# Delta rule: output additions placed behind the next step's first level, the turned matrix copied by ScalarE, a straight third step

### What is the reference?

```python
def gdn_chunked(q, k, v, g, beta, s0, emit):          # chunks of 64 tokens, 4 heads of 64
    ...
    gcum = jnp.cumsum(gc, axis=-1)
    decay = jnp.exp(jnp.where(tri, gcum[..., :, None] - gcum[..., None, :], NEG))
    kb = kc * bc[..., None]
    lmat = jnp.where(strict, jnp.einsum('nbhid,nbhjd->nbhij', kb, kc) * decay, 0.0)
    tmat = lax.linalg.triangular_solve(eye + lmat, eye, left_side=True, lower=True)
    u = tmat @ (vc * bc[..., None])
    w = tmat @ (kb * jnp.exp(gcum)[..., None])
    k_dec = kc * jnp.exp(gcum[..., -1:] - gcum)[..., None]
    attn = jnp.einsum('nbhid,nbhjd->nbhij', qc, kc) * decay
    q_dec = qc * jnp.exp(gcum)[..., None]

    def step(state, xs_c):
        u_new = u_c - jnp.einsum('bhcd,bhde->bhce', w_c, state)
        s_new = state * gl[..., None, None] + jnp.einsum('bhcd,bhce->bhde', kd_c, u_new)
        o = jnp.einsum('bhcd,bhde->bhce', qd_c, state) + jnp.einsum('bhij,bhje->bhie', a_c, u_new)
        return s_new, o
```

### Which lines change?

VectorE no longer adds a step's outputs at the step's end, but in the next step, behind the updates of the first level; the wait of TensorE on these additions moves from the step's opening to the product that overwrites their bank. The turned matrix `LT` is copied by ScalarE. `T` gets a ready signal of its own, ahead of `TT`, so that the first level's first product waits for `T` and `LT` and its second for `TT`. GpSimd and VectorE drop waits on the additions. Step 2 is written out ahead of the loop, which keeps six iterations.

```diff
--- before.py
+++ after.py
@@ -1471,9 +1471,9 @@
     un = st.sb("un", [P, 4, C])
 
     names = ("gathered scaled dg_ready gj_ready e_in e_ready kq_turned kq_ready gram_ready "
-             "l_ready at_ready lt_turned t_next x_prod x_ready tt_prod t_ready").split()
+             "l_ready at_ready lt_turned lt_ready t_first t_next x_prod x_ready tt_prod t_ready").split()
     (gathered, scaled, dg_ready, gj_ready, e_in, e_ready, kq_turned, kq_ready, gram_ready,
-     l_ready, at_ready, lt_turned, t_next, x_prod, x_ready, tt_prod, t_ready) = ([st.sem(f"{n}{d}") for d in D2] for n in names)
+     l_ready, at_ready, lt_turned, lt_ready, t_first, t_next, x_prod, x_ready, tt_prod, t_ready) = ([st.sem(f"{n}{d}") for d in D2] for n in names)
 
     names = ("att_turned att_ready qd_turned qdt_ready u_prod u_ready w_prod w_ready kd_ready glz_ready s_reset "
              "ws_prod un_ready s_ready o_prod o_taken waits_met vec_step").split()
@@ -1491,8 +1491,9 @@
         prepare(0, tiles_of(0))
         body(0, 1, tiles_of(1))
         body(1, 2, tiles_of(2))
-        with eng.Fori(0, NTL - 1) as i:
-            body(i + 2, i + 3, (i + 1, NTL - 2 - i))
+        body(2, 3, tiles_of(3))
+        with eng.Fori(0, NTL - 2) as i:
+            body(i + 3, i + 4, (i + 2, NTL - 3 - i))
         body(STEPS - 1, None, None)
 
     def slot(b, half):
@@ -1586,23 +1587,28 @@
                     unit(d, LTP, of(L), eye).then_inc(lt_turned[d], 1)
 
             def levels(s):
-                if not (isinstance(s, int) and s == 0):
-                    wait_step(o_taken, s)
                 for d in D2:
                     wait_step(at_ready[d], s + 1)
                     mm = by_z(d, ATT, of(At), eye)
                 mm.then_inc(att_turned, 1)
                 for lv in range(LEVELS):
                     for d in D2:
-                        wait_step(t_next[d], s * LEVELS + lv + 1)
+                        if lv == 0:
+                            wait_step(t_first[d], s + 1)
+                            wait_step(lt_ready[d], s + 1)
+                        else:
+                            wait_step(t_next[d], s * LEVELS + lv + 1)
                         unit(d, XP, of(LT), of(T)).then_inc(x_prod[d], 1)
                     if lv == 0:
+                        wait_step(s_ready, 2 * s + 1)
                         for d in D2:
                             wait_step(scaled[d], s + 1)
                             mm = by_z(d, QD, of(qd), eye)
                         mm.then_inc(qd_turned, 1)
                     for d in D2:
                         wait_step(x_ready[d], s * LEVELS + lv + 1)
+                        if lv == 0:
+                            wait_step(t_next[d], s * LEVELS + 1)
                         mm = unit(d, TXT, of(X), of(TT))
                         if lv < LEVELS - 1:
                             mm = unit(d, TX, of(TT), of(X))
@@ -1612,6 +1618,8 @@
                     mw = by_z(d, WP, of(kbe), of(TT))
                     if d == 1:
                         mw.then_inc(w_prod, 1)
+                    if d == 0 and not (isinstance(s, int) and s == 0):
+                        wait_step(o_taken, s)
                     mu = by_z(d, UP, of(TT), of(vb))
                 mu.then_inc(u_prod, 1)
 
@@ -1679,7 +1687,7 @@
                     nc.gpsimd.tensor_tensor(kbe[:, d], k, per_head(sc, d, 5), ALU.mult).then_inc(scaled[d], 1)
 
             def body(s, nxt, tiles):
-                wait(pool, o_taken, s)
+                wait(pool, o_prod, 2 * s)
                 for d in D2:
                     k = x3[:, d, FW:2 * FW].rearrange("p (h n) -> p h n", h=4)
                     kk = nc.gpsimd.tensor_tensor(kd[:, d], k, per_head(sc, d, 4), ALU.mult)
@@ -1709,6 +1717,9 @@
                 for d in D2:
                     act.wait_ge(e_in[d], s + 1)
                     nc.scalar.activation(E[:, d], E[:, d], ACT.Exp).then_inc(e_ready[d], 1)
+                for d in D2:
+                    act.wait_ge(lt_turned[d], s + 1)
+                    nc.scalar.copy(LT[:, d], at(d, LTP)).then_inc(lt_ready[d], 1)
 
             def prepare(s, tiles):
                 gather(s, tiles)
@@ -1772,11 +1783,9 @@
                         o = V.tensor_tensor(T[:, d], L[:, d], mask(M["gd_lvl"][:, 0, d]), ALU.mult)
                     link(o)
                     for d in D2:
-                        dve.wait_ge(lt_turned[d], s + 1)
-                        o = V.tensor_copy(LT[:, d], at(d, LTP))
-                    link(o)
+                        V.tensor_tensor(T[:, d], mask(M["gd_eye"][:]), T[:, d], ALU.subtract).then_inc(t_first[d], 1)
                     for d in D2:
-                        V.tensor_tensor(T[:, d], mask(M["gd_eye"][:]), T[:, d], ALU.subtract)
+                        dve.wait_ge(lt_ready[d], s + 1)
                         o = V.tensor_tensor(TT[:, d], LT[:, d], mask(M["gd_lvl"][:, 1, d]), ALU.mult)
                     link(o)
                     for d in D2:
@@ -1784,14 +1793,17 @@
 
                 return decays, exponents, weights, lower, inverses
 
-            def levels(s):
-
+            def levels(s, own):
+
+                if isinstance(s, int):
+                    before = tiles_of(s - 1) if s else None
+                else:
+                    before = (own[0] - 1, own[1] + 1)
                 for lv in range(LEVELS):
                     for d in D2:
                         dve.wait_ge(x_prod[d], s * LEVELS + lv + 1)
                         V.tensor_tensor(X[:, d], at(d, XP), mask(M["gd_lvl"][:, lv + 2, d]), ALU.mult).then_inc(x_ready[d], 1)
                     if lv == 0:
-                        wait(dve, o_taken, s)
                         for c in range(2):
                             for d in range(2):
                                 o = V.tensor_copy(glz[RS[c], c ^ d, :], sc[RS[c], d, 6, :])
@@ -1804,6 +1816,8 @@
                             continue
                         V.tensor_tensor(TT[:, d], TT[:, d], at(d, TXT), ALU.subtract)
                         V.tensor_tensor(T[:, d], T[:, d], at(d, TX), ALU.subtract).then_inc(t_next[d], 1)
+                    if lv == 0 and before is not None:
+                        add_output(s - 1, before)
 
             def decay_state(s, z):
                 dve.wait_ge(s_ready, 2 * s + z + 1)
@@ -1831,7 +1845,7 @@
                         last = V.tensor_tensor(o, o, ps[RS[c], OP, z * FW:(z + 1) * FW], ALU.add)
                 last.then_inc(o_taken, 1)
 
-            PER = 6
+            PER = 5
 
             def linker(s):
                 n = [0]
@@ -1852,8 +1866,8 @@
                 inverses()
 
             def body(s, nxt, tiles):
-                levels(s)
                 own = tiles_of(s) if isinstance(s, int) else (tiles[0] - 1, tiles[1] + 1)
+                levels(s, own)
                 if nxt is None:
                     for z in range(2):
                         decay_state(s, z)
@@ -1873,7 +1887,6 @@
                 correct(s, 1)
                 lower(1)
                 next_state(s, 1)
-                add_output(s, own)
                 inverses()
 
             all_steps(dve, prepare, body)
```

### What did one profiled run look like?

How to read it: one execution, slowest core, us unless ns; L and a number is a source line. 1 busy time by engine, 2 the same in 40 slices (tenths; PEclk the granted TensorE clock), 3 DMA queues, 4 the chain that set the end, 5 groups by cost and what they waited for, 6 DMA issues and landing times. The chain is left out here.

```text
span 4481.4 us, 76150 instructions
## 1 busy us (share of the span) xinstructions
PE 4010.6 (89%) x29996; PEld 2427.4 (54%) x29997; DVE 1769.1 (39%) x3807; ACT 765.4 (17%) x1622; POOL 515.8 (12%) x587
## 2 busy tenths in 40 slices
PE   5989998978889899999988998999887798999997
PEld 2444666657774444444433456666677643444443
DVE  3341516356766511111134324154666563111114
ACT  2100404121111111111112003041211121111111
POOL 0000000011103321111021000000111133111102
PEclk8999999989989999999988999999899999999998
DMA  8106100140003426875555011010100123767746
GB/s 315 61 5 253 39 1 17 32 189 4 4 3 132 158 76 229 312 285 204 206 212 204 0 32 39 1 30 19 39 4 4 50 94 131 272 252 280 289 165 253
DMA packets 168410, 548.17 MB, mean 122 GB/s; under 512 B 43584, under 2 KB 74712, under 8 KB 136314
## 3 DMA queue, kind: packets, MB, share of 16 engines
q1 hardware_dynamic: 119738, 376.01, 23.2%
q0 software_dynamic: 27936, 93.38, 5.8%
q10 hardware_dynamic: 20448, 74.46, 4.1%
HBM read 442.92 MB, written 100.87 MB: 121 GB/s over the span
## 5 line engine op out<-in xcount | busy, mean ns | idle before, releaser
L2444 PE MATMUL ps<-wgu_ex,hT 128*128 x1696 | 755.9, 599 | 11.7 <-issue 9.0
L2444 PEld LDWEIGHTS ps<-wgu_ex,hT 128*128 128x128 f32 x1696 | 318.5, 193 | 374.3 <-issue 374.3
L1553 PE MATMUL ps<-hT 64*64 64x64 f32 x10240 | 382.3, 228 | 51.1 <-DVE hT L1806 20.7
L1553 PEld LDWEIGHTS ps<-hT 64*64 64x64 f32 x10240 | 354.5, 143 | 73.3 <-issue 63.9
L2424 PE MATMUL ps<-wd_ex,hidT_moe 128*128 x848 | 381.7, 593 | 2.1 <-DVE hidT_moe L2518 2.1
L2512 DVE TENSOR_TENSOR hid_moe<-sg_moe,ps 128x256 f32<-128x256 f32 x106 | 44.6, 421 | 702.6 <-ACT sg_moe L2482 702.6
L1966 PE MATMUL ps<-w_out_gm,mixed 128*128 128x512 f32 x576 | 253.7, 599 | 1.8 <-ACT mixed L2039 1.8
L2424 PEld LDWEIGHTS ps<-wd_ex,hidT_moe 128*128 128x128 f32 x848 | 153.2, 190 | 155.5 <-issue 155.5
L1240 PE MATMUL ps<-hT,w_gd 128*128 128x512 f32 (+1 forms) x576 | 215.1, 535 | 10.2 <-DMA w_gd<-in_w_in 10.2
L451 PE MATMUL ps<-hT,w_hy 128*128 128x512 f32 (+1 forms) x480 | 198.0, 575 | 0.7 <-DMA w_hy<-in_w_in 0.7
L2504 DVE COPY y_moe<-ps 128x512 f32<-128x512 f32 x106 | 73.3, 692 | 302.5 <-PE ps L2424 302.5
(11 more groups left out here) (406 smaller groups left out, 5734.7 us busy)
## 6 DMA issues: line engine op xcount, KB each, us to landing
wgu_ex<-in_moe_gate SPq DMA_DIRECT2D x64, 1024.0 KB, 7.9
wgu_ex<-in_moe_up SPq DMA_DIRECT2D x64, 1024.0 KB, 10.6
wd_ex<-in_moe_down SPq DMA_DIRECT2D x64, 1024.0 KB, 12.5
y_dram<-y_moe ACTq DMA_DIRECT2D x106, 512.0 KB, 8.7
w_front<-in_w_ada SPq DMA_DIRECT2D x12, 2048.0 KB, 17.4
ada_wa<-in_w_ada SPq DMA_DIRECT2D x12, 2048.0 KB, 8.8
y_dram<-zero_gd SPq DMA_DIRECT2D x32, 512.0 KB, 15.0
x_dram<-x_mix ACTq DMA_DIRECT2D x18, 512.0 KB, 2.6
```

Of the source, the lines that this page charges most:

```text
L1553: mm = nc.tensor.matmul(ps[RS[c], 2 * d + place[0], col:col + C], lhs(d, h, c), rhs(d, h, c), start=True, stop=True)
L2444: mm = nc.tensor.matmul(g.ps[:, 2 + q, :], xT[:, q, k, :], wgu[:, bass.ds(place, 1), :, k, :].rearrange("p o i n -> p (o i) n"), start=k = ...
```

### How fast was the old version?

| | us |
|---|---|
| median of three runs | 4481.58 |
| lowest and highest run | 4468.58, 4486.73 |
| the profiled execution's own time | 4483.5 |
| span of its trace | 4481.4 |
| TensorE (PE) busy in the span | 4010.6 (89%) |
| VectorE (DVE) busy | 1769.1 (39%) |
| ScalarE (ACT) busy | 765.4 (17%) |
| the level products, L1553, 10240 matmuls, busy | 382.3 |

### Did it help?

Run time stayed within half a per cent, down by 0.17%.

The changed kernel takes 4471.3 us against 4479.7 us (medians of 15 runs each): a ratio of 0.9983, 95% interval 0.9975 to 0.9992. That is 8.4 us less; 24 us were forecast. One of the 15 runs of the changed kernel took 6584.3 us at a mean granted clock of 0.592, and the ratio leaves it out. The profiled execution took 4477.9 us (span 4476.1).

The account below looks back on a forecast made before the run. Each delta step was taken as one TensorE and VectorE chain, the next step waiting for VectorE's tail. 8 x 3.7 us saved, 10 x 1.2 lost, some 18 net, 24 with an earlier stall: 4458 us, range 4436 to 4478.

Parts of the forecast that it names:

- Straight passages gain, because the first level starts 3.2 us earlier: Straight step-to-step passages: additions (1.51 us), matrix copy (0.76) and VectorE's wait for the first product (0.97) leave the stretch.
- 3.7 us per straight passage (2.0 for the order, 1.7 for the clock): Each of eight straight passages: 2.0 us net from reordering, 1.7 us more from closing TensorE's pause and its low clock.
- At back edges the earlier signals buy nothing: Loop back edges: TensorE's stall, up to 3.7 us, read as branch and code fetch, outlasts VectorE's tail; pause and clock stay.
- The moved additions cost their 1.2 us: Ten back edges: additions put behind the first level delay the second level, costing 1.2 us each.
- both forecast prices: Passages between steps: 3.7 us saved at each straight one, 1.2 us lost at each back edge.
- some 6 more for a stall that begins earlier: Back edges: TensorE's stall, no longer waiting on the additions, begins earlier, adding a few us and raising 18 to 24.
- The strongest way to the other side: Slower case: clock gives nothing back, back edges lose 2.5 us each, 25 us against 16, ending at 4491; slower 0.06.

### Why the prediction missed: a back edge that fetches its code lost twice what was allowed

The main cause of the small gain: at the loop's back edges (the jumps from a turn's end to the next turn's start) TensorE fetches its code again, and that fetch, not the tail that the change shortens, releases the next step. Ten of eighteen passages between steps are such back edges. There the moved additions are pure cost, and TensorE's stop and clock got worse as well: they lost 25.6 us, and the eight straight passages gained 24.3. With all steps written out in both kernels the same change is worth 59.6 us (4489.1 to 4429.5 us); with the loops' code moved to where most turns need no fetch, 49.3 us (4502.9 to 4453.6); as the loops lie, 8.4 us.

- **Straight passages gain, because the first level starts 3.2 us earlier: right.** From a step's last state to the first level's mask it went from 7.08 to 3.87 us. The granted clock was 1.00 where it had been 0.75 in such a stretch, and TensorE no longer pauses ahead of it.
- **3.7 us per straight passage (2.0 for the order, 1.7 for the clock): too even.** In the first layer four passages went from 153.0 to 133.3 us (4.9 each): 10.0 us less idle time of TensorE, and 9.8 us less for the same products, at a mean granted clock of 0.98 instead of 0.88. In the second they went from 147.4 to 142.9 (1.1 each): 3.9 us less idle time and 0.6 us less for the products. The 1.7 us had been read from two passages of the first layer. In the second layer TensorE stops within straight code too, 1.6 us ahead of the second level's products for instance, with no releaser: 7.4 us in the four passages, against 2.5 in the first layer; that was not followed to its cause.
- **At back edges the earlier signals buy nothing: right.** In the first layer TensorE stood still 3.4 us and more, VectorE waited 4.0 us, and the first mask came 8.0 us after the state, as before. That it is the fetch of code was read out of a wait without a releaser; the runs show it. In a kernel whose loop had one more turn (and which added each step's outputs to the next step's rows), 1 packet came over the instruction queue in 200 us of the second layer's loop against 43, and the back edges took 33.1 to 34.5 us. In the changed kernel with its code moved, a turn without packets took 33.1 us and one with them 38.75 us. The Trainium skill (Runtime: NRT & Kernel Launch, section Instruction fetch mechanics) says that instructions come in blocks of 16 KiB and that a taken branch whose target is outside the current window of two pages must wait for a fetch. The packets here are of that size (43 in 0.70 MB), and turns with and without the wait both occur; but a turn that fetched took about nine packets and others ran with none, so more than two such blocks were held here, and the measurement decides.
- **"The moved additions cost their 1.2 us" at each of ten back edges: the step that failed.** Ten back edges lost 25.6 us, 2.6 each. The additions had about the price forecast: with them put back at the step's end and the rest kept, the kernel took 4454.3 us instead of 4471.3, and its ten back edges gave 11.4 us back, 1.1 each. The other 1.4 each was not in the sum, which left stop and clock at a back edge as they were. In the second layer it is the stop: TensorE's waits without a releaser in five back edges went from 27.0 to 34.0 us, and the first mask came at 10.8 us after the state instead of 9.3, with the additions moved or not. TensorE stopped after one record of the turn for 2.5 to 3.0 us, where it had stopped after seven for about 2 us; in the turns that fetched after the loop's code was moved there was no such second stop, so it hangs on where the code lies. That the written-out step and the changed waits brought the code to the worse place is argued, not shown. In the first layer it is the clock: with the additions back TensorE was idle in the five back edges for as long as before the change (31.9 against 31.8 us), but the same products took 159.5 us instead of 154.4, at a granted clock of 0.90 instead of 0.94. Why the clock was lower is not shown.
- **The same price where the code lies alike.** With the loops' code moved in both kernels, a back edge that fetched took 37.7 us in the kernel before (mean of four) and 38.7 in the changed one (of three), a loss of 1.0 us; one that did not fetch took 36.9 (of eight) and 33.7 (of seven), a gain of 3.2. One execution of each kernel shows this; there both forecast prices nearly hold.
- **The sum.** Forecast were 8 x 3.7 - 10 x 1.2, or 18 us, and some 6 more for a stall that begins earlier. The passages of the profiled executions give 24.3 - 25.6, nothing, and the first step of each layer 4.0 us together. The 6 us did not come: at back edges TensorE's stop began 0.9 us after the state in both kernels. The time lies inside the forecast range, the gain is a third of the forecast.
- **The strongest way to the other side** (a clock that gives nothing back and back edges that lose 2.5 us each, 4491 us): its second half came true, its first did not, and the two nearly cancel.

Still open: why three of ten turns fetched although the code lay in the same place, why the first layer's back edges got a lower clock, and what the straight code of the second layer waits for.

### What carries over to other kernels?

Before work is taken off the tail of a loop's body, look at what TensorE does at the back edge. A wait without a releaser at the turn's first products, in turns with packets on the instruction queue and not in turns without, is a fetch. Work beside it is free, so moving that work elsewhere makes it cost. A change that lengthens or shifts the code of a loop is also a change of where it is fetched: compare the same passages in both traces, and test with the loop written out on both sides. Here the gain was 60 us without the loop and 8 with it.

### What did the runs show of the hardware that was not expected?

- Loops of the same TensorE instructions (about 870 matmuls and as many weight loads a turn) were fetched at every turn, at some turns or at none, depending on where the code lay: 33.1 to 34.6 us a turn with the instruction queue quiet, 38.5 to 42.8 with packets, in the changed kernel and its variants with the additions moved.
- In the kernel before, whose tail on VectorE is longer, the same difference was under 1 us: 36.9 us a turn without packets and 37.7 with them, on average.
- A fetch at the changed kernel's back edges showed as a wait of 3.4 to 4.3 us ahead of the turn's first product, and a second one of up to 3.0 us within its first 42 matmul records. With the code moved the second one was gone, and the first took 4.3 to 4.6 us.
- 170 semaphore increments in a row on TensorE came with a pause of 25.4 us, 100 with 14.7 us: about 0.15 us each, if the pause is theirs.
